# Attention loops of a two-block network: the order of the parts within one step on ScalarE and VectorE

**Profile.** The page is one execution under the profiler, slowest core; times in us unless marked ns, Lnnn a source line. Parts: engine busy times, 40 slices in busy tenths (PEclk is TensorE's granted clock), DMA queues, the critical chain, the costliest instruction groups (busy, mean ns, idle before and its releaser), DMA issues.

```text
span 3518.8 us, 36793 instructions
## 1 busy us (share of the span) xinstructions
PE 3251.2 (92%) x14026; PEld 2467.2 (70%) x14026; DVE 1842.2 (52%) x3008; ACT 971.0 (28%) x1810; POOL 901.5 (26%) x566
## 2 busy tenths in 40 slices
PE   7999999887889998989999899998998899799988
PEld 3577788555557886668888788887867787465457
DVE  1499992466664447862331544444233416866661
ACT  2320111355562003561000200000212312655450
POOL 0133233000002323654332433332233342200002
PEclk9999999999999999999999999999999899898799
DMA  8012232100001110111432111112111210000012
GB/s 210 13 48 63 90 99 96 72 18 7 18 19 42 48 42 31 49 49 52 135 104 101 63 49 48 48 50 103 59 54 58 69 47 30 1 1 13 0 57 76
DMA packets 185861, 196.37 MB, mean 56 GB/s; under 512 B 12257, under 2 KB 152029, under 8 KB 184029
## 3 DMA queue, kind: packets, MB, share of 16 engines
q1 hardware_dynamic: 170669, 142.08, 13.8%
q10 hardware_dynamic: 15024, 51.98, 4.0%
HBM read 153.15 MB, written 40.89 MB: 55 GB/s over the span
## 4 chain that ended last, share of the span: by engine, by line
PE 68%; DVE 10%; issue 9%; POOL 4%; ACT 4%; DMA 2%; DVEq 1%; ACTq 1%; POOLq 1%; SPq 0%
PE psum L625 66%; DVE arena L1681 3%; PE psum L629 3%; DVE rounded L1681 2%; DVE arena L1684 2%; POOL stat L1166 1%; DVE arena L1838 1%; POOL arena L1220 1%; DMA arena<-z_d 1%; ACT arena L1292 1%; POOL rounded L1177 1%; DVE arena L1826 1%; POOL arena L1237 1%; ACTq L1298 0%; DMA z_d<-arena 0%
## 5 line engine op out<-in xcount | busy, mean ns | idle before, releaser
L625 PE MATMUL psum<-rounded,rounded 128*128 128x512 f32 (+2 forms) x9504 | 2202.1, 392 | 110.3 <-DVE rounded L1681 93.6
L625 PEld LDWEIGHTS psum<-rounded,rounded 128*128 128x128 f32 x9504 | 1800.0, 191 | 484.1 <-issue 97.2
L625 PE MATMUL psum<-arena 128*128 128x512 f32 (+15 forms) x2450 | 768.9, 486 | 32.3 <-DVE negmax L1838 8.3
L1175 POOL CAST rounded<-arena 128x1024 fp32r<-128x1024 f32 (+1 forms) x190 | 206.9, 1089 | 1723.7 <-DMA arena<-in_w_in 824.0
L625 PEld LDWEIGHTS psum<-arena 128*128 128x128 f32 (+4 forms) x2450 | 405.6, 202 | 320.9 <-issue 260.9
L1292 ACT ACTIVATE arena<-psum 128x512 f32<-128x512 f32 (+9 forms) x572 | 310.5, 569 | 886.1 <-PE psum L625 756.1
L1177 POOL TENSOR_TENSOR rounded<-arena,rounded 128x1024 fp32r<-128x1024 f32 (+1 forms) x190 | 465.9, 2452 | 28.2 <-issue 1.3
L629 PE MATMUL psum<-ident,arena 128*128 128x128 f32 (+1 forms) x1816 | 291.7, 303 | 107.9 <-ACT arena L1308 26.0
L629 PEld LDWEIGHTS psum<-ident,arena 128*128 128x128 f32 (+1 forms) x1816 | 233.0, 154 | 192.2 <-issue 62.6
L1681 DVE TENSOR_TENSOR arena<-arena,psum 128x512 f32<-128x512 f32 (+1 forms) x176 | 125.8, 733 | 353.9 <-PE psum L625 334.5
L1681 DVE TENSOR_TENSOR rounded<-arena,rounded 128x1024 fp32r<-128x1024 f32 (+1 forms) x132 | 198.4, 1534 | 210.6 <-ACT rounded L1295 210.0
(11 more groups left out here) (137 smaller groups left out, 1492.1 us busy)
## 6 DMA issues: line engine op xcount, KB each, us to landing
arena<-in_w_in SPq DMA_DIRECT2D x84, 512.0 KB, 3.7
arena<-in_w_ffn_up SPq DMA_DIRECT2D x44, 512.0 KB, 3.8
arena<-in_w_ffn_down SPq DMA_DIRECT2D x22, 512.0 KB, 3.6
z_d<-arena ACTq DMA_DIRECT2D x32, 256.0 KB, 3.1
gate_d<-arena ACTq DMA_DIRECT2D x16, 512.0 KB, 3.8
arena<-in_w_ssm_out SPq DMA_DIRECT2D x16, 512.0 KB, 4.2
arena<-z_d SPq DMA_DIRECT2D x8, 1024.0 KB, 4.8
arena<-gate_d ACTq DMA_DIRECT2D x16, 512.0 KB, 3.5
```

The source lines that it names most:

```text
L625: return pe.matmul(out, lhsT, rhs, start=start, stop=stop)
L1175: pool.tensor_copy(high_part, raw)
```

**Timings so far.**

| what | value |
|---|---|
| median of 3 runs | 3518.79 us (3518.3 to 3520.79) |
| the profiled execution: time, span | 3520.79 us, 3518.8 us |
| TensorE (PE) busy | 3251.2 us, 92% |
| VectorE (DVE) busy | 1842.2 us, 52% |
| ScalarE (ACT) busy | 971.0 us, 28% |
| GpSimd (POOL) busy | 901.5 us, 26% |

**Reference program.**

```python
# first block: 16 heads, keys in a latent space of 128, bias by distance, top-k mask
def block(args):                      # one block of 128 queries
    ...
    logits = jnp.einsum("bqhc,bqkc->bhqk", qb, c_sel) * scale
    logits = logits + jnp.moveaxis(bias, -1, 1)
    logits = jnp.where((dist >= 0)[:, None], logits, -jnp.inf)
    p = jax.nn.softmax(logits, axis=-1)
    return jnp.einsum("bhqk,bqkc->bqhc", p, c_sel)

# second block: 8 heads (MLA), 4 heads of two maps each (diff), 4 heads on 256 memory tokens
sc = jnp.where(causal_mask(start, s), jnp.einsum('bqhd,bkhd->bhqk', qblk, k) * scale, NEG_INF)
o  = jnp.einsum('bhqk,bkhd->bqhd', jax.nn.softmax(sc, axis=-1), v)
a  = p[:, :, 0] - lam * p[:, :, 1]                         # diff: two softmaxes, subtracted
```

**Patch.** No instruction is added or taken away. In both loops the parts of one step are put in another order on ScalarE and on VectorE. ScalarE had: copy of the finished product, copies of the transposes, exponential, key stack; it now has: key stack, exponential, copies of the transposes, copy of the product. VectorE had: normalisation of the unit two back, mask (in the second loop the finished product stood between them), key stack; it now has: key stack, mask, normalisation, and in the second loop the product last. TensorE's order stays.

```diff
--- before.py
+++ after.py
@@ -1393,15 +1393,14 @@
 
             stack_highs(0)
             for s in range(STEPS1):
-                if s - 1 in summed_at1:
-                    u = units1[summed_at1[s - 1]]
-                    name, h = sweep_of(u), u["h"]
-                    here = slice(512 * (u["i"] // 4), 512 * (u["i"] // 4) + 512)
-                    half = slice(64 * (h % 2), 64 * (h % 2) + 64)
-                    copy(attT[half, h // 2, here], name, psum_of(name)[half, :])
-                    if h % 2 and u["i"] == TT - 1:
-                        act.wait_ge(*written(name))
-                        act.dma_start(attT_d[:, (h // 2) * S:(h // 2 + 1) * S], attT[:, h // 2, :]).then_inc(attT_out, 16)
+                if s in stacked_at1:
+                    stack_highs(stacked_at1[s])
+                if s < N1:
+                    u = units1[s]
+                    act.wait_ge(*written(("S", s)))
+                    p = probs1[s % len(probs1)][:, 0:u["nk"] * P]
+                    act.activation(p, p, ACT.Exp, scale=-1.0, bias=negmax[:, s % 4:s % 4 + 1],
+                                   accum_out=rsum[:, s % 8:s % 8 + 1]).then_inc(exp_ready, 1)
                 if s in turned_at1:
                     n = turned_at1[s]
                     u = units1[n]
@@ -1414,14 +1413,15 @@
                         off = pT1_columns(u, 4 * grp) + (u["i"] % 4) * P / Kf
                         copy(at(off, 4, step_)[:, 0:m, 0:P], name,
                              psum_of(name)[:, 0:m * P].rearrange("p (a b) -> p a b", b=P))
-                if s < N1:
-                    u = units1[s]
-                    act.wait_ge(*written(("S", s)))
-                    p = probs1[s % len(probs1)][:, 0:u["nk"] * P]
-                    act.activation(p, p, ACT.Exp, scale=-1.0, bias=negmax[:, s % 4:s % 4 + 1],
-                                   accum_out=rsum[:, s % 8:s % 8 + 1]).then_inc(exp_ready, 1)
-                if s in stacked_at1:
-                    stack_highs(stacked_at1[s])
+                if s - 1 in summed_at1:
+                    u = units1[summed_at1[s - 1]]
+                    name, h = sweep_of(u), u["h"]
+                    here = slice(512 * (u["i"] // 4), 512 * (u["i"] // 4) + 512)
+                    half = slice(64 * (h % 2), 64 * (h % 2) + 64)
+                    copy(attT[half, h // 2, here], name, psum_of(name)[half, :])
+                    if h % 2 and u["i"] == TT - 1:
+                        act.wait_ge(*written(name))
+                        act.dma_start(attT_d[:, (h // 2) * S:(h // 2 + 1) * S], attT[:, h // 2, :]).then_inc(attT_out, 16)
                 if s in split_at1:
                     k = split_at1[s]
                     act.wait_ge(attT_out, 16 * (k + 1))
@@ -1631,21 +1631,6 @@
             act.wait_ge(phase_done, 4 * 9)
 
             for s in range(STEPS2):
-                if s in turned_at:
-                    n = turned_at[s]
-                    u = subs2[n]
-                    pT = pT2[u["i"] // 4]
-                    if (u["i"] % 4 == 0 or u["ph"] == "e") and sweep_before(n) is not None:
-                        act.wait_ge(*completed(sweep_before(n)))
-                    here = slice((u["i"] % 4) * P, (u["i"] % 4 + 1) * P)
-                    for grp in range(last_group(u) + 1):
-                        name = ("T", N1 + n, grp)
-                        if u["ph"] == "e":
-                            copy(pT[:, grp, :], name)
-                            continue
-                        m = min(4, u["nk"] - 4 * grp)
-                        copy(pT[:, 4 * grp:4 * grp + m, here], name,
-                             psum_of(name)[:, 0:m * P].rearrange("p (a b) -> p a b", b=P))
                 if s < len(subs2):
                     u, g = subs2[s], N1 + s
                     p = probs2[probs_slot(s)][:, 0:u["nk"] * P]
@@ -1665,6 +1650,21 @@
                         act.wait_ge(*written(("S", g)))
                         act.activation(p, p, ACT.Exp, scale=-1.0, bias=negmax[:, s % 4:s % 4 + 1],
                                        accum_out=rsum[:, s % 8:s % 8 + 1]).then_inc(exp_ready, 1)
+                if s in turned_at:
+                    n = turned_at[s]
+                    u = subs2[n]
+                    pT = pT2[u["i"] // 4]
+                    if (u["i"] % 4 == 0 or u["ph"] == "e") and sweep_before(n) is not None:
+                        act.wait_ge(*completed(sweep_before(n)))
+                    here = slice((u["i"] % 4) * P, (u["i"] % 4 + 1) * P)
+                    for grp in range(last_group(u) + 1):
+                        name = ("T", N1 + n, grp)
+                        if u["ph"] == "e":
+                            copy(pT[:, grp, :], name)
+                            continue
+                        m = min(4, u["nk"] - 4 * grp)
+                        copy(pT[:, 4 * grp:4 * grp + m, here], name,
+                             psum_of(name)[:, 0:m * P].rearrange("p (a b) -> p a b", b=P))
                 for j in range(2):
                     if s == pair_end[j] + 1:
                         act.wait_ge(*written(("PV", "d", 2 * j + 1, 1)))
@@ -1816,14 +1816,8 @@
             dve.wait_ge(bias_in, 16)
 
             for s in range(STEPS1):
-                n = s - 2
-                if 0 <= n < N1:
-                    p = probs1[n % len(probs1)][:, 0:units1[n]["nk"] * P]
-                    r = rinv[:, n % 8:n % 8 + 1]
-                    dve.wait_ge(exp_ready, n + 1)
-                    dve.reciprocal(r, rsum[:, n % 8:n % 8 + 1])
-                    dve.drain()
-                    dve.tensor_scalar(p, p, r, None, ALU.mult).then_inc(probs_ready, 1)
+                if s - 1 in stacked_at1:
+                    stack_lows(stacked_at1[s - 1])
                 if s < N1:
                     u, name = units1[s], ("S", s)
                     w = u["nk"] * P
@@ -1838,8 +1832,14 @@
                     dve.tensor_tensor_reduce(
                         out=probs1[s % len(probs1)][:, 0:w], in0=out[:, 0:w], in1=u["mask"], scale=1.0, scalar=3e38,
                         op0=ALU.add, op1=ALU.min, accum_out=negmax[:, s % 4:s % 4 + 1]).then_inc(empty(name), 1)
-                if s - 1 in stacked_at1:
-                    stack_lows(stacked_at1[s - 1])
+                n = s - 2
+                if 0 <= n < N1:
+                    p = probs1[n % len(probs1)][:, 0:units1[n]["nk"] * P]
+                    r = rinv[:, n % 8:n % 8 + 1]
+                    dve.wait_ge(exp_ready, n + 1)
+                    dve.reciprocal(r, rsum[:, n % 8:n % 8 + 1])
+                    dve.drain()
+                    dve.tensor_scalar(p, p, r, None, ALU.mult).then_inc(probs_ready, 1)
                 if s in split_at1:
                     k = split_at1[s]
                     low_part(("hB", k), hBlo[k], hT[:, k, :], hBhi[k])
@@ -2193,6 +2193,20 @@
             dve.wait_ge(phase_done, 4 * 9)
 
             for s in range(STEPS2):
+                if s < len(subs2):
+                    u, name = subs2[s], ("S", N1 + s)
+                    w = u["nk"] * P
+                    dve.wait_ge(*completed(name))
+                    held = held_by(s)
+                    if u["ph"] == "e":
+                        dve.tensor_reduce(negmax4[u["four"]], psum_of(name).rearrange("p (a b) -> p a b", b=MEMT),
+                                          axis=AX.X, op=ALU.min).then_inc(maximum4, 1)
+                    else:
+                        if held is not None and not first_map(subs2[held]):
+                            dve.wait_ge(*completed(("T", N1 + held, last_group(subs2[held]))))
+                        dve.tensor_tensor_reduce(
+                            out=probs2[probs_slot(s)][:, 0:w], in0=psum_of(name)[:, 0:w], in1=u["mask"], scale=1.0, scalar=3e38,
+                            op0=ALU.add, op1=ALU.min, accum_out=negmax[:, s % 4:s % 4 + 1]).then_inc(empty(name), 1)
                 n = s - 2
                 if n in blocks2 and subs2[n]["ph"] == "e":
                     p = probs2[probs_slot(n)].rearrange("p (a b) -> p a b", b=MEMT)
@@ -2230,20 +2244,6 @@
                     else:
                         z = zT[half, h // 2 + (6 if u["ph"] == "e" else 0), here]
                         tt_(z, o, z, ALU.mult).then_inc(empty(name), 1)
-                if s < len(subs2):
-                    u, name = subs2[s], ("S", N1 + s)
-                    w = u["nk"] * P
-                    dve.wait_ge(*completed(name))
-                    held = held_by(s)
-                    if u["ph"] == "e":
-                        dve.tensor_reduce(negmax4[u["four"]], psum_of(name).rearrange("p (a b) -> p a b", b=MEMT),
-                                          axis=AX.X, op=ALU.min).then_inc(maximum4, 1)
-                    else:
-                        if held is not None and not first_map(subs2[held]):
-                            dve.wait_ge(*completed(("T", N1 + held, last_group(subs2[held]))))
-                        dve.tensor_tensor_reduce(
```

(2 more changed lines are left out.)

**After the run.** New time over old: 1.0164, so slower.

The changed kernel takes 3576.44 us (median, 3573.62 to 3580.11) against 3518.68 us before: 57.8 us more, a ratio of 1.0164 (95% interval 1.0146 to 1.0181). Slower, as forecast, but by more than three times the 15 us forecast and outside the range of 3498 to 3566 us.

The account below looks back on a forecast made before the run. No engine full in the first loop, so hand-overs count; TensorE bounds the second. Net 1 us lost a head over 16 heads, plus 2 us, gave 3537 us; shaded towards the gain, 3534 us was predicted, range 3498 to 3566.

Parts of the forecast that it names:

- a gain of 2 us a head from the earlier key stack: First loop: TensorE's 49.2 us in 14 waits for the key stack's subtraction shrink, saving 2 us a head.
- a loss of 3 us a head from later copies: First loop: copies of product and transposes behind the exponential delay two products in each head, together 3 us a head.
- VectorE's mask ahead of the normalisation: VectorE still does one normalisation between consecutive score masks, so the mask first releases PSUM hardly earlier.
- the step that failed: Second loop, 3062 to 3366 us: TensorE, busy 296.18 of 304 us, bounds it; only some 2 us lost.
- The strongest counter-case: First loop: most of the 49.2 us goes, later copies hide behind long products; some 35 us saved, 3484 us.

**Why the direction was right and the size wrong.**

**The measured loss, stated outright.** The change lost 57.8 us. In the traces the first attention loop grew by 19.4 us and the second by 36.2. In both, instructions that TensorE waits for, copies that give PSUM banks back and normalisations, were moved behind instructions that work on the newest scores. TensorE then stood idle 9.8 us longer in the first loop and 12.6 in the second; in the other 33.2 us the same matmuls were busy longer, most of it at a lower granted clock. Put back one at a time, the product, the normalisation and the copies of transposes each gave back 24 to 28 us: the order is the cause, but what makes the clock fall with it is open.

**First loop: the mechanism was right, and the net came near by luck, as two errors largely cancelled.** The prediction set a gain of 2 us a head from the earlier key stack against a loss of 3 us a head from later copies, 16 us net; 19.4 were measured. The gain was put at 32 us and the loss at 48, and both are smaller. The stack moved alone to the head of the step made the loop 20.8 us shorter, 1.3 a head; of the 49.2 us that TensorE had waited for it most came back as other waits, its idle time falling by 11.2 us. ScalarE's other two moves cost 40.8 us, 2.5 a head: the kernel that had all of the change but these two ran the loop in 389.7 us, the changed kernel in 430.5 us. Of the 40.8 us, the product's copy moved last made 18.3 us (389.7 to 408.0), and the exponential moved ahead of the copies the other 22.5. The split goes by that order: with the product's copy at the head, the same exponential cost 37.7 us (389.7 to 427.4). VectorE's mask ahead of the normalisation, which the prediction held for nearly without effect, did nothing for the first loop by itself, 390.3 to 389.7 us. It did where ScalarE's exponential stood ahead of the copies: with the mask ahead as well, and the product's copy at the head, the loop took 427.4 us in place of 454.2.

That ScalarE could not copy what lay ready is a matter of its fixed order: it idled 172.1 us in this loop for masks (100.6 before), while TensorE waited 80.3 us (48.4 + 31.9) for its copies, against 0.7 us before. The Trainium skill, "PSUM — Partial Sum Buffer", section "Engine vs sequencer instructions", says that the queues of ScalarE and VectorE are strict first in, first out; the trace agrees, with these 172.1 us beside these 80.3. The 80.3 us are not the loss: with the product's copy moved last in the kernel before, TensorE waited 72.3 us for ScalarE's copies, other waits went, and the loop kept its length (411.0 us).

**Second loop: this is the step that failed.** The prediction gave it 2 us, because TensorE was busy 296.18 of 304 us there and so seemed to set its time whatever the others did. It lost 36.2 us. The stretch that the prediction read also ended where the attention on memory begins, and 9.3 us of the loss came there. The busy share told that TensorE had no idle time, not how much room the hand-overs around it had. In MLA, where it was busy 147.71 of 147.71 us, the changed kernel left it idle 7.4 us, 0.96 or 1.35 us a time until VectorE, behind a mask and a normalisation, had taken the finished product out of its bank. In the differential part, where the normalisation's last step alone lasts 1.15 us, one such wait is 2.70 us, all but the last 0.6 for the normalisation.

Most of it takes the product behind both the mask and the normalisation. With the product put back ahead of the mask the second loop gave back 24.7 us, with the normalisation put back ahead of the mask 24.5 us, with ScalarE's copies put back only 5.7. Alone, the product moved last cost this loop 4.0 us, and ScalarE's exponential ahead of the copies, added to the kernel with the key stack first, 8.1. The mask ahead of the normalisation, with the product ahead of both, made the loop's first two parts 5.8 us longer (147.9 + 153.8 = 301.7 us with the key stack alone, 147.7 + 159.8 = 307.5 with the mask ahead as well). Product last and mask ahead together, with ScalarE's copies put back, made them 24.4 us longer than in the kernel before (325.7 against 301.3 us), far more than the two alone.

**The clock made the waits dearer; the prediction had no term for it.** The clock (1.0 is 2.4 GHz, 0.5 is 1.2 GHz) stood at either level for some of each stretch, and the figures are means. Of the 36.2 us only 12.6 are longer idle time of TensorE; in the other 23.6 the same matmuls were busy longer. The granted clock of the differential part went from 0.76 to 0.70 and that of the memory part from 0.98 to 0.74, so that the 223 matmuls of the memory part took 60.48 us in place of 47.40. With the product put back, 19.2 of the 24.7 us that the loop gave back were shorter busy time. The first loop is alike: of the 40.8 us that ScalarE's two moves cost there, 15.1 are idle time and 25.7 longer busy time, at 0.90 in place of 0.96. What makes the clock fall there is open. The kernel with key stack and mask ahead alone showed a slow memory part as well (67.7 us at 0.76), the changed kernel with the copies of transposes put back a part of it (63.2 us at 0.88), and with the product or the normalisation put back none (55.3 and 55.0 us at 0.97). No run was made for it.

**The strongest counter-case** was most of the 49.2 us saved with the later copies hidden, 3484 us. Its first half exists in part: with the key stack moved alone nearly all of that wait went, and the kernel took 3501.7 us. Its second half does not: the later copies cost 40.8 us.

**What to carry to other kernels.**

In a loop where one engine takes turns between old and new units, put first what gives a buffer back to the busiest engine, and last what waits for the newest result: an instruction behind a wait is as late as that wait. An instruction can be both: the mask waits for the newest scores and gives their bank back, and putting it first was worth nothing or 27 us in the first loop here, by what stood beside it. A full engine (100% busy) is no proof that a reorder around it is free; look in the timeline at how long before their next use its buffers come back. When several parts change places at once, add each alone and also put each back: here the late product alone cost 0.2%, and in the changed kernel it was worth 28 us.

**What the runs showed of the hardware that was not expected.**

The clock can stay at its lower level through a stretch in which TensorE never idles. It was at full speed as the changed kernel entered the memory part at 3410.67 us, fell some 1 us later while TensorE was busy without a gap, and stayed at half for the next 30 us. The columns: stretch and length in us; busy time and number of instructions of TensorE, of its weight loads, of VectorE, ScalarE and GpSimd; granted clock; DMA share; GB/s.

```profile
3408.40:3411.60 3.20, 3.20 (x11) 1.72 (x11) 0.82 (x1) 0.97 (x4) 0.00 (x0) 1.00 0.03 8
3411.80:3442.00 30.20, 30.20 (x91) 22.18 (x91) 20.00 (x26) 18.52 (x65) 0.00 (x0) 0.50 0.00 1
3442.50:3470.00 27.50, 27.50 (x119) 16.75 (x118) 11.62 (x18) 10.48 (x23) 2.90 (x1) 1.00 0.00 0
```

In the kernel before, the same part had idle time and yet the full clock:

```profile
3372.00:3382.00 10.00, 7.72 (x42) 5.82 (x41) 8.97 (x12) 9.34 (x35) 0.00 (x0) 1.00 0.00 1
```

The part before it, the differential attention, runs at a mixed clock in both kernels (0.76 and 0.70), and both enter the memory part at the full clock. That it fell there in the one and not in the other goes with some 10 us of difference; no run shows why.
